# A gated linear recurrence's head loop: gates scanned as a product, one logarithm and exponentials for the reciprocal, gates made on GpSimd, five PSUM homes for the first projections

**Profile.** How to read it: one execution, slowest core, us unless ns; L and a number is a source line. 1 busy time by engine, 2 the same in 40 slices (tenths; PEclk the granted TensorE clock), 3 DMA queues, 4 the chain that set the end, 5 groups by cost and what they waited for, 6 DMA issues and landing times.

```text
span 2030.1 us, 34759 instructions; the slowest of 8 cores (2015.4 to 2030.1 us)
## 1 busy us (share of the span) xinstructions
PE 1636.1 (81%) x10464; PEld 862.4 (42%) x10464; DVE 1511.2 (74%) x1957; ACT 1366.4 (67%) x1715; POOL 389.0 (19%) x732
## 2 busy tenths in 40 slices
PE   2789988899888888899986599877787787876787
PEld 1355555555455545555554344332232232322333
DVE  2856767767776767877678366559989999997887
ACT  2756676757666667766776233378999999998722
POOL 1002221221222112222122200002322423223000
PEclk9799999999999989999998699888888898898889
DMA  9321133222422122111123956222132232314336
GB/s 198 106 47 33 34 70 60 43 39 50 70 45 42 25 39 49 32 32 26 39 39 53 215 164 209 86 32 31 22 52 32 33 41 32 52 16 159 90 105 212
DMA packets 124686, 139.65 MB, mean 69 GB/s; under 512 B 100036, under 2 KB 100164, under 8 KB 120406
## 3 DMA queue, kind: packets, MB, share of 16 engines
q0 software_dynamic: 42208, 54.53, 17.6%
q1 hardware_dynamic: 79224, 74.50, 12.9%
q10 hardware_dynamic: 3072, 8.39, 1.3%
HBM read 160.01 MB, written 36.11 MB: 97 GB/s over the span
## 4 chain that ended last, share of the span: by engine, by line
PE 42%; ACT 19%; issue 18%; DVE 16%; DMA 2%; POOLq 1%; DVEq 1%; POOL 1%; ACTq 0%; SPq 0%
PE ps L725 18%; PE ps L621 5%; PE ps L663 5%; PE ps L928 3%; ACT arena L1292 3%; PE ps L987 2%; PE ps L964 2%; ACT arena L1161 2%; DVE arena L1581 2%; DMA arena<-o 2%; DVE arena L1750 2%; ACT L1129 2%; POOLq L456 1%; DVE arena L1590 1%; DVE arena L1506 1%
## 5 line engine op out<-in xcount | busy, mean ns | idle before, releaser
L725 PE MATMUL ps<-arena 128*128 128x512 bf16 (+1 forms) x2560 | 557.8, 371 | 56.9 <-ACT arena L1129 52.7
L725 PEld LDWEIGHTS ps<-arena 128*128 128x128 bf16 x2560 | 245.3, 100 | 315.8 <-issue 109.8
L504 POOL TENSOR_SCALAR arena<-arena,small 128x128 bf16<-128x128 f32 x544 | 190.6, 371 | 561.9 <-DVE arena L1506 303.8
L987 PE MATMUL ps<-arena 128*128 128x512 bf16 (+1 forms) x640 | 177.1, 397 | 55.2 <-ACT arena L1292 50.9
L928 PE MATMUL ps<-arena 128*128 128x512 bf16 (+1 forms) x640 | 153.1, 406 | 59.7 <-DVE arena L1677 56.8
L1138 ACT ACTIVATE arena<-ps 128x512 f32<-128x512 f32 (+1 forms) x160 | 86.4, 551 | 168.1 <-PE ps L725 166.3
L1292 ACT ACTIVATE arena<-ps,rgvh 128x512 f32<-128x512 f32 (+1 forms) x320 | 179.8, 654 | 11.4 <-PE ps L987 7.8
L1506 DVE SCALAR_TENSOR_TENSOR arena<-arena,small,ps 128x128 f32<-128x128 f32 x512 | 144.4, 342 | 38.4 <-PE ps L777 35.1
L1522 DVE TENSOR_TENSOR arena<-ps,mask 128x512 bf16<-128x512 f32 x144 | 93.1, 684 | 95.8 <-PE ps L804 95.6
L745 PE MATMUL ps<-arena 128*128 128x256 bf16 x1152 | 142.1, 279 | 15.2 <-DVE arena L1514 15.2
L964 PE MATMUL ps<-arena 128*128 128x512 bf16 x512 | 125.5, 403 | 30.3 <-ACT arena L1307 30.1
(11 more groups left out here) (176 smaller groups left out, 3200.9 us busy)
## 6 DMA issues: line engine op xcount, KB each, us to landing
arena<-hgw POOLq DMA_DIRECT2D x16, 1024.0 KB, 9.2
arena<-adaw POOLq DMA_DIRECT2D x12, 1024.0 KB, 9.6
arena<-x SPq DMA_DIRECT2D x4, 2048.0 KB, 35.4
arena<-rgw POOLq DMA_DIRECT2D x32, 256.0 KB, 6.7
arena<-x SPq DMA_DIRECT2D x16, 512.0 KB, 5.2
x<-arena SPq DMA_DIRECT2D x16, 512.0 KB, 3.0
arena<-x SPq DMA_DIRECT2D x64, 128.0 KB, 3.7
out<-arena ACTq DMA_DIRECT2D x64, 128.0 KB, 2.6
```

The lines of the kernel that those rows point to most:

```text
L504: e.tensor_scalar(out=Sbf[di][:, n, :], in0=Tst[di][(j - 1) % 4], scalar1=RV[d][:, n:n + 1], scalar2=1.0, op0=ALU.mult, op1=ALU.mult).then ...
L725: mm = e.matmul(pb[k % 2][:, 0:sz], lhsT=wq[:, kc, i * 128:(i + 1) * 128], rhs=hT0[:, kc, s0:s0 + sz], start=(kc == 0), stop=(kc == 7))
L987: mm = e.matmul(PU[u % 3][:, 0:sz], lhsT=axb[hh % 2][:, (axi * 2 + d) * 2 + ic, ao * 128:(ao + 1) * 128], rhs=xcb[hh % 2][:, ic, s0:s0 + s ...
```

**Starting point.**

| | value |
|---|---|
| time, median of 3 runs (lowest to highest) | 2117.32 us (2037.43 to 2152.59) |
| the profiled execution, span of its slowest core | 2030.1 us |
| spans of the 8 cores in it | 2015.4 to 2030.1 us |
| mean granted TensorE clock of each core | 0.916 to 0.918 |
| busy share of the span | TensorE 81%, VectorE 74%, ScalarE 67%, GpSimd 19% |
| chain that ended last, by engine | TensorE 42%, ScalarE 19%, issue 18%, VectorE 16% |

**Computes.**

```python
def _hgrn2_chunk_scan(q, k, logf, v, s0):
    ...
    def step(S, inp):
        qc, kc, gc, vc = inp
        b = jnp.cumsum(gc, axis=2)
        diff = b[:, :, :, None, :] - b[:, :, None, :, :]
        decay = jnp.exp(jnp.where(lower_tri, diff, -jnp.inf))
        scores = jnp.einsum('bhtk,bhsk,bhtsk->bhts', qc, kc, decay)
        o = (jnp.einsum('bhts,bhsv->bhtv', scores, vc)
             + jnp.einsum('bhtk,bhkv->bhtv', qc * jnp.exp(b), S))
        b_last = b[:, :, -1:, :]
        S = (jnp.exp(b_last[:, :, 0, :])[..., None] * S
             + jnp.einsum('bhsk,bhsv->bhkv', kc * jnp.exp(b_last - b), vc))
        return S, o
    ...

def hgrn2_mixer(h_ctx, h_lat, w_in, lb, norm_g, w_out, need_ctx):
    def prep(hh):
        q, v, zf, zb, g = jnp.split(hh @ w_in, 5, axis=-1)
        q = jax.nn.silu(q.astype(F32))

        def forget(z):
            f = lb + (1.0 - lb) * jax.nn.sigmoid(z.astype(F32))
            return _heads(jnp.log(f)), _heads(1.0 - f)

        return _heads(q), _heads(v.astype(F32)), forget(zf), forget(zb), g
    ...
    def readout(o, g):
        B, H, T, V = o.shape
        o = _rms(o.transpose(0, 2, 1, 3), norm_g.reshape(H, V)).reshape(B, T, H * V)
        o = o * jax.nn.silu(g.astype(F32))
        return o.astype(w_out.dtype) @ w_out
```

**Change tried.** Inside the heads loop, the gate f itself (not its logarithm) is made by GpSimd from the tanh, in place, one tensor_scalar for each z projection (ten per head), and VectorE scans the product of the gates with max against a tile that is one at each chunk start. The scanned product is used directly for half of Q and K; the reciprocal for the other half is one Ln and one Exp(-x) over the unit, the Exp in two instructions. The exponential over the chunk rates goes, and GpSimd multiplies instead of adding. The first five projections of heads 2 and on have PSUM banks 1, 6, 7, 2 and 0; the projections t >= 6 and those of heads 0 and 1 alternate banks 0 and 1 as before, t = 5 is in bank 1. The sum-of-squares matmul of output block 4 moves from bank 6 to bank 0 for all but the last head. The six late masked-score tiles move from du[1] to lu[1], the modulation weights from lu[1] to lu[0]; the modulation product and its copy move from the end of a head's step into the following head's.

```diff
--- before.py
+++ after.py
@@ -121,8 +121,6 @@
         ABv = small[:, 228:246]
         BBv = small[:, 246:264]
         Rv = small[:, 264:300]
-        TRv = small[:, 524:560]
-        nc1v = small[:, 560:576]
         clv = small[:, 322:354].rearrange("p (c d) -> p c d", d=2)
         cl2v = small[:, 354:386].rearrange("p (c d) -> p c d", d=2)
         clhv = small[:, 386:418].rearrange("p (c d) -> p c d", d=2)
...
         Pm = [pm_late[:, 512 * i:512 * i + 512] for i in range(6)] + [A.bf16(512) for _ in range(3)]
 
         A.at(19200)
@@ -168,7 +166,7 @@
         junk0 = A.bf16(1024)
         A.at(0)
         wada = [A.bf16(8 * 512).rearrange("p (k n) -> p k n", n=512) for _ in range(4)]
-        wmod = lu[1][:, 0:2048].bitcast(BF16).rearrange("p (k n) -> p k n", n=512)
+        wmod = lu[0][:, 0:2048].bitcast(BF16).rearrange("p (k n) -> p k n", n=512)
         stage_m = lu[1][:, 2048:2560]
 
         A.at(0)
...
@@ -485,19 +481,26 @@
                 e.wait_ge(p_v, 9 * g)
             e.dma_start(out=wv, in_=hgv_d[g]).then_inc(ld_wv, 16)
 
+        def pool_forget(e, h, bi, i):
+            k = (h * 5 + bi) * 4 + i
+            sv = su_view(bi, i)
+            e.wait_ge(a_ev, k + 1)
+            e.tensor_scalar(out=sv, in0=sv, scalar1=c1v[:, h:h + 1], scalar2=c0v[:, h:h + 1], op0=ALU.mult, op1=ALU.add).then_inc(g_F, 1)
+
         def pool_rates(e, h):
             e.wait_ge(v_ex, 8 * h + 8)
             if h > 0:
-                e.wait_ge(a_R, h)
-            e.tensor_tensor(out=TRv[:, 1:18], in0=AFv[:, 1:18], in1=BFv[:, 0:17], op=ALU.add).then_inc(g_TR, 1)
-            e.tensor_tensor(out=TRv[:, 18:35], in0=ABv[:, 0:17], in1=BBv[:, 1:18], op=ALU.add).then_inc(g_TR, 1)
-            e.tensor_tensor(out=TRv[:, 35:36], in0=ABv[:, 17:18], in1=BBv[:, 0:1], op=ALU.add).then_inc(g_TR, 1)
-
-        def pool_states(e, h):
-            e.wait_ge(a_R, h + 1)
-            if h > 0:
-                e.wait_ge(p_o, 5 * h)
-            for j in range(1, 18):
+                e.wait_ge(g_S, 34 * h)
+            e.tensor_tensor(out=Rv[:, 1:18], in0=AFv[:, 1:18], in1=BFv[:, 0:17], op=ALU.mult).then_inc(g_R, 1)
+            e.tensor_tensor(out=Rv[:, 18:35], in0=ABv[:, 0:17], in1=BBv[:, 1:18], op=ALU.mult).then_inc(g_R, 1)
+            e.tensor_tensor(out=Rv[:, 35:36], in0=ABv[:, 17:18], in1=BBv[:, 0:1], op=ALU.mult).then_inc(g_R, 1)
+
+        def pool_states(e, h, js):
+            for j in js:
+                if j == 1:
+                    e.wait_ge(g_R, 3 * h + 3)
+                    if h > 0:
+                        e.wait_ge(p_o, 5 * h)
                 for di, d in enumerate(DIRS):
                     n = ORDER[d][j]
                     e.wait_ge(v_T, 34 * h + 2 * (j - 1) + di + 1)
...
             load_wv(e, 0)
-            for s in range(-1, NH):
+            for bi in range(5):
+                pool_forget(e, 0, bi, 1)
+                pool_forget(e, 0, bi, 2)
+            load_wq(e, 1)
+            pool_rates(e, 0)
+            load_wv(e, 1)
+            for s in range(NH):
                 hp, ha = s + 1, s
-                if 0 <= ha < 8:
+                if hp < NH:
+                    for bi in range(2):
+                        pool_forget(e, hp, bi, 1)
+                        pool_forget(e, hp, bi, 2)
+                pool_states(e, ha, range(1, 4))
+                if hp < NH:
+                    pool_forget(e, hp, 2, 1)
+                    pool_forget(e, hp, 2, 2)
+                pool_states(e, ha, range(4, 8))
+                if hp < NH:
+                    pool_forget(e, hp, 3, 1)
+                    pool_forget(e, hp, 3, 2)
+                if ha < 8:
                     load_wm(e, ha)
-                if ha >= 0:
-                    pool_states(e, ha)
+                pool_states(e, ha, range(8, 12))
+                if hp < NH:
+                    pool_forget(e, hp, 4, 1)
+                pool_states(e, ha, range(12, 16))
+                if hp < NH:
+                    pool_forget(e, hp, 4, 2)
                 if hp + 1 < NH:
                     load_wq(e, hp + 1)
-                if ha >= 0:
-                    cast_wo1(e, ha)
+                pool_states(e, ha, range(16, 18))
+                cast_wo1(e, ha)
                 if hp < NH:
                     pool_rates(e, hp)
                 if s % 2 == 1 and (s + 3) // 2 < 8:
...
@@ -712,17 +738,31 @@
                 return []
             return [(g, u) for u in (range(5) if s % 2 == 0 else range(5, 9))]
 
+        def pj_bank(h, t):
+            return pb[(1, 6, 7, 2, 0)[t]] if h >= 2 and t < 5 else pb[t % 2]
+
         def pe_proj(e, h, bi, i):
             k = (h * 5 + bi) * 4 + i
             s0, sz = TBS[bi]
             if bi == 0 and i == 0:
                 e.wait_ge(ld_wq, 16 * (h + 1))
-            if k >= 2:
-                e.wait_ge(a_ev, k - 1)
-            if h >= 2 and bi == 0 and i < 2:
-                e.wait_ge(a_rl, 5 * (h - 2) + 3 - i)
+            t = 4 * bi + i
+            if h < 2 or t >= 6:
+                if k >= 2:
+                    e.wait_ge(a_ev, k - 1)
+            elif t == 0:
+                e.wait_ge(a_ev, 20 * h)
+                e.wait_ge(a_rl, 5 * (h - 2) + 2)
+            elif t < 3:
+                e.wait_ge(v_ro, 5 * (h - 2) + t)
+            elif t == 3:
+                e.wait_ge(v_v, sum(len(v_units(r)) for r in range(-1, h - 1)))
+            elif t == 4:
+                e.wait_ge(a_rl, 5 * (h - 1))
+            else:
+                e.wait_ge(a_ev, 20 * h + 1)
             for kc in range(8):
-                mm = e.matmul(pb[k % 2][:, 0:sz], lhsT=wq[:, kc, i * 128:(i + 1) * 128], rhs=hT0[:, kc, s0:s0 + sz],
+                mm = e.matmul(pj_bank(h, t)[:, 0:sz], lhsT=wq[:, kc, i * 128:(i + 1) * 128], rhs=hT0[:, kc, s0:s0 + sz],
                               start=(kc == 0), stop=(kc == 7))
             mm.then_inc(p_pj, 1)
 
...
@@ -841,8 +884,10 @@
                     mm = e.matmul(oc, lhsT=Sbf[di][:, n, :], rhs=Q[:, di, cs], start=False, stop=(di == ds[-1]))
             mm.then_inc(p_o, 1)
 
-        def ss_bank(b):
-            return pb[3][:, 256:512] if b == 3 else pb[(0, 1, 0, 3, 6)[b]]
+        def ss_bank(h, b):
+            if b == 3:
+                return pb[3][:, 256:512]
+            return pb[(0, 1, 0, 3, 0 if h < NH - 1 else 6)[b]]
 
         def pe_ss(e, h, b):
             k = 5 * h + b
@@ -857,8 +902,11 @@
             elif b == 2:
                 e.wait_ge(a_rl, 5 * h + 1)
             elif b == 4:
-                e.wait_ge(v_ro, 5 * h + 1)
-            e.matmul(ss_bank(b)[:, 0:sz], lhsT=ones_bf[:], rhs=osq[k % 2][:, 0:sz], start=True, stop=True).then_inc(p_ss, 1)
+                if h < NH - 1:
+                    e.wait_ge(a_rl, 5 * h + 3)
+                else:
+                    e.wait_ge(v_ro, 5 * h + 1)
+            e.matmul(ss_bank(h, b)[:, 0:sz], lhsT=ones_bf[:], rhs=osq[k % 2][:, 0:sz], start=True, stop=True).then_inc(p_ss, 1)
 
         def pe_heads(e):
             for s in range(-1, NH):
...
@@ -1147,35 +1199,26 @@
             e.copy(out=KT[k % 2][:, :, 0:n, :],
                    in_=pb[3].bitcast(BF16).rearrange("p (d q k) -> p d q k", d=2, k=128)[:, :, 0:n, :]).then_inc(a_kt, 1)
 
-        def act_ln(e, h, u):
-            e.wait_ge(a_ev, 20 * h + (8 if u == 0 else 20))
-            if 0 < h < 9 and u == 1:
-                e.wait_ge(st_wm, 16 * h)
-                e.wait_ge(p_wm, h)
-            if h == 9 and u == 1:
-                e.wait_ge(st_fr, 32)
-            if h == 0 and u == 0:
+        def act_inverse(e, h, u):
+            w = TU[u][1] * 128
+            e.wait_ge(v_scan, 8 * h + 4 * u + 4)
+            if h == 0:
                 e.wait_ge(n_hb, 18)
-            if h > 0:
+            else:
                 e.wait_ge(v_Q, 8 * h - 4 + 4 * u)
-            e.activation(out=lu[u], in_=su[u], func=AF.Ln, scale=c1v[:, h:h + 1], bias=c0v[:, h:h + 1]).then_inc(a_ln, 1)
-
-        def act_exp(e, h, u):
-            e.wait_ge(v_scan, 8 * h + 4 * u + 4)
-            e.wait_ge(v_ex, 8 * h + 4 * u + 4)
-            w = TU[u][1] * 128
-            e.activation(out=lu[u][:, 0:w], in_=du[u][:, 0:w], func=AF.Exp).then_inc(a_E, 1)
-            e.activation(out=lu[u][:, w:2 * w], in_=du[u][:, w:2 * w], func=AF.Exp, scale=-1.0).then_inc(a_E, 1)
-            e.wait_ge(a_E, 8 * h + 4 * u + 2)
-            e.activation(out=du[u][:, 0:w], in_=du[u][:, 0:w], func=AF.Exp, scale=-1.0).then_inc(a_E, 1)
-            e.activation(out=du[u][:, w:2 * w], in_=du[u][:, w:2 * w], func=AF.Exp).then_inc(a_E, 1)
-
-        def act_rates(e, h):
-            e.wait_ge(g_TR, 3 * h + 3)
-            if h > 0:
-                e.wait_ge(g_S, 34 * h)
-                e.wait_ge(v_T, 34 * h)
-            e.activation(out=Rv, in_=TRv, func=AF.Exp).then_inc(a_R, 1)
+                e.wait_ge(v_K, 8 * h - 4 + 4 * u)
+                if u == 1:
+                    e.wait_ge(p_pv, 9 * h - 3)
+                    if h >= 2:
```

(177 more changed lines are left out.)

63 lines of the change are left out of this document (24 added, 39 removed).

**After the run.** The edit cost 0.75% of the run time.

The change took 2051.64 us (median of 20 runs) where the kernel before takes 2035.42 us in the same number of runs: 1.0075 times the time before, 95% interval 1.0061 to 1.009. The heads were to become 73 us faster and the kernel became about 16 us slower. That is slower beyond the interval, though by less than 2%. Some runs of either kernel are slower than the rest of its runs, up to 2181.05 us before and 2172.04 us after; the first median shown ahead, 2117.32 us, is such a run, and the ratio leaves them out.

The account below looks back on a forecast made before the run. TensorE was taken as nearly the bound in the heads, its idle time left to gain: 15 joints x 5.5 = 83 us at most, less 10 us, about 73 us off 2037 us, so 1964 us, range 1905 to 2030 us.

Parts of the forecast that it names:

- the old waits go: Where two head steps meet: TensorE's waits for first evictions, bank 6 and squares mostly vanish, 5.5 us a head, 83 us at most.
- The 17 us of projections: Where two head steps meet: five banks let TensorE run about 17 us of projections while ScalarE finishes the old head.
- ScalarE's work: In each head: four of eight long exponentials go, 4.6 us of ScalarE, beside the rates' exponential and some table loads.
- 10 us for new waits and the clock: Over the heads: 10 us taken off the gain for new waits and a slightly lower granted clock at a denser TensorE.
- what holds GpSimd back: In each head: added gates, at most 13.3 us, fit the step; if they delay state chain and scans, about 2082 us; slower 0.07.
- The sum: Whole kernel: about 73 us saved from 2037 us gives 1964 us; faster by over 2% 0.78, within 2% 0.15.

**Why the prediction was wrong.**

**The main cause.** In the change VectorE runs the next head's four scans of the large gate unit around and right behind the last state steps of the current head: they no longer wait for ScalarE's logarithm, and their place in VectorE's order moved forward. Each reads two tensors in SBUF, and while they run GpSimd hardly gets to read: the last four roundings of the state take 4.75 us where four take 1.41 us with no scan beside them. TensorE's output blocks need them, so it stands still 4.7 us in each of 15 heads, 70.5 us in all. With only those four roundings of 34 done by ScalarE and all else as in the change, the kernel took 1964.61 us, 0.9645 times the time before (0.9619 to 0.9671) and 87 us less than the change's 2051.64 us. With the scans held back until the roundings were done, four roundings took 1.41 us again and the kernel took 2022.47 us (0.9922).

The Trainium skill, page "SBUF — State Buffer", section "Who interferes with whom", states the rule behind it: "A DVE instruction with two SBUF inputs contends with a GpSimd instruction that reads SBUF", since VectorE's second input comes through a read interface that both share, and it calls the lock on what they share exclusive. The traces agree: in the joint looked at, three roundings beside three scans took 1.37, 1.52 and 1.52 us, one for each scan, and the next, behind the scans, 0.37 us; the longest in the heads took 2648 ns. The same section says that ScalarE never waits on another engine there. The trace agrees: the 64 roundings that ScalarE did took 384 to 402 ns each.

**Partly right: the old waits go.** The prediction took 5.5 us a head from three waits of TensorE: for the first evictions, for the bank of the last sum of squares, for the squares. From 300 to 1000 us the first fell from 33.9 us (about 27 us of them where two head steps meet, the rest in waits of 0.68 us later in the step) to nothing and the second from 14.9 us to nothing; the third did not shrink, it is 16.4 us where it was 11.9 us. With the five banks undone the kernel took 2104.11 us, 52 us more than the change, and waited 37.3 us for first evictions again. The wait for the bank did not come back in that kernel, so it ended for another reason, which stays open. And later in the step the projections wait 16.0 us for evictions of z, where that was 0.2 us. So of this step the first term is shown, the second came true without its reason, and the third failed. The 17 us of projections that five banks were to allow come from no row either: in the trace before, 32 such matmuls in a row take 7.07 to 9.34 us, so by estimate five units of eight take 9 to 12 us.

**Right: ScalarE's work.** Four long exponentials a head left, and its busy time fell from 1366.4 to 1253.6 us. A busy time by itself says nothing of TensorE's waits.

**Wrong: 10 us for new waits and the clock.** This is the term that failed. The new wait alone is 70.5 us, and with it the granted clock from 300 to 1000 us fell from 0.96 to 0.93. The prediction expected a lower clock from a denser TensorE; the traces show it where TensorE had stood still. The 4 us stretch in which one such wait ended shows 0.57. The kernel before has the same at its own waits: behind one of 4.42 us for the first eviction, the next 4 us show 0.50. With the wait for the roundings gone TensorE was busier, 634 us of 700 against 610 us before the change, its longest wait there was 2.5 us, and the clock was 0.99. On cores whose traces are complete, a head's step then shrinks from 63.9 to 58.1 us: 3.8 us of that is idle time and 2.0 us is busy time of the same matmuls, 54.7 us a step against 52.6 us.

**Wrong: what holds GpSimd back.** The prediction counted GpSimd's added work, at most 1.48 us for a gate of 512 columns, found room in the step and named the gates as the way to a slower kernel. Its price held: a gate of 512 columns takes 1.32 us in the mean, 0.77 us where nothing holds it up. With no gate on GpSimd at all, 53.9 of the 70.5 us of the wait stayed, so the gates' place in its queue is worth about 17 us. What it left out is what VectorE does at the same moment. In the kernel before, the same kind of scan ran too (two SBUF inputs, 1465 ns for 640 columns), but after GpSimd's last rounding: in one joint the roundings ended at 515.8 us, the logarithm ran from 516.2 to 518.7 us and the scans started at 519.0 us. The logarithm was not all that kept them apart: VectorE also cast a unit of v between its last state step and the scans, from 516.3 to 517.0 us. The change took the logarithm away, moved that cast behind the scans, put one scan ahead of the last mask and gave GpSimd the gates; how much each of these brought the two together no run shows.

**The sum.** From 2035 us, the prediction's 73 us give 1962 us, and the kernel without the collision took 1964.61 us. The gain was there and was lost to one wait: 87 us given back against about 71 us won, so 16 us slower. That 1962 and 1964.61 us meet so closely is luck. The prediction had 5.5 us of waits fall away in each of 15 steps, less 10 us in all. Without the collision a step fell from 62.3 to 58.1 us, 63 us over 15 steps; only 2.5 us a step of that is idle time, and 1.7 us is the same matmuls taking less time beside a clock of 0.99 where it was 0.96, which the prediction had counted as a loss.

**Left open.** Whether VectorE's two-input products of Q and K stretch roundings elsewhere in the step was not measured by itself; those roundings end no wait of TensorE in the trace of the change.

**What to carry to other kernels.**

Before an operation of VectorE with two SBUF inputs is freed to start earlier, look at what GpSimd does in that place and who waits for it: a minimum and median that stay while the maximum of a group grows (372 ns and 2648 ns here) was the sign of it. Here it paid most to give the few GpSimd operations that end a chain to ScalarE, which had room there; making VectorE wait instead removed most of the same stall and gave much of it back in VectorE's later work (29 us won against 87 us). When room on an engine is counted, count it at the moment where its result is needed and not over the step.

**What the runs showed of the hardware.**

Three 128x128 roundings on GpSimd beside three 640-column scans of VectorE took 1.37, 1.52 and 1.52 us, against 0.37 us without. The slowing goes both ways: in the change the 640-column scan took 1610 ns in the mean beside GpSimd's work and 1466 ns in the kernel whose scans waited for the roundings. The 4 us stretch of TensorE in which a wait of 4.85 us ended shows a granted clock of 0.57, so such a stall cost more than its idle time: with it gone a step lost 3.8 us of idle time and 2.0 us of busy time.
